# Scan steps of a two-layer diffusion backbone reordered: projections spread over all steps of a group, states one step ahead and last in their steps, modulation weights in a buffer of their own

### What is the reference?

```python
def even_layer(x, cond, h0f, h0b, p):
    shift, scale, gate = adaln(cond, p["ada_w"], p["ada_b"])
    h = x * (1 + scale) + shift
    proj = h @ p["w_in"]
    ya, hf, hb = ssd_mixer(proj[..., :A_IN], h0f, h0b, p)      # branch A
    yb = conformer_conv_mixer(proj[..., A_IN:], p)             # branch B
    y = jnp.concatenate([ya, yb], axis=-1) @ p["w_out"]
    return layer_norm(ALPHA * x + gate * y, p["ln_g"], p["ln_b"]), hf, hb

def ssd_mixer(pa, h0f, h0b, p):      # 4 groups of 4 heads, chunks of 128 tokens, both directions
    ...                              # xs, B, C = silu(conv4(projection)); dt = softplus(...)
    yf, hf = ssd_chunked_scan(xs, dtf, af, bm, cm, h0f)
    yb, hb = ssd_chunked_scan(rev(xs), rev(dtb), ab, rev(bm), rev(cm), h0b)
    y = yf + rev(yb) + a_d * xs
    y = y * silu(z);  y = rms_norm_per_group(y) * a_norm_w

def ssd_chunked_scan(...):
    cb = einsum("bcign,bcjgn->bcijg", cm, bm)
    y_diag = einsum("bcijg,bcijgr,bcjgrp->bcigrp", cb, lmat, xdt)
    chunk_states = einsum("bcjgn,bcjgr,bcjgrp->bcgrpn", bm, decay_end, xdt)
    h_final, h_in = lax.scan(lambda h, i: (h * i[0] + i[1], h), h0, (chunk_decay, chunk_states))
    y_off = einsum("bcign,bcigr,bcgrpn->bcigrp", cm, exp(acs), h_in)

def conformer_conv_mixer(pb, p):
    u = depthwise_conv31(val * sigmoid(glu_gate))
    return silu(layer_norm(u)) * silu(gate)
```

### What was edited?

The filler of a group is dealt out over the 12 steps of the group before it in another order, and the first `raw` of a group moves into step 11 of the group before that one. `first_states` and the first of `chunk_states` with a carried state move one step ahead (into step 11), and the remaining ones stand last in their steps, two a step. `in_order` moves from POOL to ACT; its input `ybP` lies in the weight slot `w1`'s upper half. The modulation weights of layer 1 no longer pass between the projection weights: blocks 0 and 1 go through a buffer of their own (`wx`), and all four are taken in steps 28, 32, 34 and 37. CB goes into the upper half of one of two `py` banks, after the decay exponents, and is written once `py` of two steps ago has been read. Loads of branch B's gate and tile are separate, the final states of a group are stored in two steps, `NORMS` has other steps, and the last output weights of layer 1 (`wout1 1 1`) load in group 5 of 16 in place of after group 15. `LUCK` seeds the search for buffer addresses. The mirrored reordering of ACT's loop, one bank pool and the order of some transfers on SP are left out of the diff below.

```diff
--- before
+++ after
@@ -24,12 +24,12 @@
 QOFF = [0, 34, 68]
 NPOS, XW = 196, 200
 NWT = 16
-LUCK = 22
+LUCK = 14
 ROFF = [2, 261, 520]
 RL = 1545
 CONVA = [(0, 0, 256), (259, 256, 256), (518, 512, 512), (518 + 512, 1024, 512)]
 
-BANKS = {"any": (0, 1, 2, 3, 4, 5, 6), "fill": (0, 1, 2), "CB": (3,), "seg0": (4,), "seg1": (5,), "po": (6,), "py": (7,)}
+BANKS = {"any": (0, 1, 2, 3, 4, 5, 6), "fill": (0, 1, 2), "seg0": (4,), "seg1": (5,), "po": (6,), "py": (3, 7)}
 
 SST = [(0, 1), (1, 0), (2, 3), (3, 2)] + [(4 + k, 11 - k) for k in range(7)]
 NS = 48
@@ -219,20 +219,22 @@
     tuB = A.buf("tuB", 512, F32, 9, 9)
     vst = {n: A.buf(n, k, F32, 8, 8) for n, k in (("vs1", 48), ("vs2", 48), ("vmean", 12), ("vmsq", 12), ("vvar", 12), ("vnmr", 12))}
 
-    We.append(kt(A.buf("We2", 8 * 512, BF16, 10, 10)))
+    We.append(kt(A.buf("We2", 8 * 512, BF16, 9, 10)))
     lnB = {1: [A.buf("ln%s1" % n, D, F32, 10, 10) for n in "gb"]}
     tmpb = {1: A.buf("tmpb1", D, F32, 10, 10)}
 
     Wo = [[kt(A.buf("Wo%d%d" % (h, nh), 8 * 512, BF16, 5, 7)) for nh in range(2)] for h in range(2)]
     ybT = {tb: kt(A.buf("ybT%d" % tb, 8 * 512, BF16, 6 if tb == 0 else 7, 7)) for tb in range(3)}
 
-    ybP = A.buf("ybP", 8 * NPOS, BF16, 4.2, 4.2).rearrange("p (q m) -> p q m", q=8)
+    ybP = wflat[1][:, 2048:2048 + 8 * NPOS].rearrange("p (q m) -> p q m", q=8)
     ybN = A.buf("ybN", NTOK, BF16, 4.2, 4.2)
     tmpb[0] = A.buf("tmpb0", D, F32, 6, 7)
     lnB[0] = [A.buf("ln%s0" % n, D, F32, 7, 8) for n in "gb"]
     bcl = [[A.buf("bcl%d_%d" % (k, r), 128, BF16, 6, 8) for r in range(2)] for k in range(8)]
 
     adabg = {0: tmpb[0], 1: A.buf("adabg1", D, F32, 8, 8)}
+
+    wx = A.buf("wx", 8 * 512, BF16, 4.2, 4.2)
 
     rhsA = A.buf("rhsA", NT * 512, BF16, 1, 6).rearrange("p (c r i) -> p c r i", c=NT, r=4)
     NL = A.buf("NL", NTOK, BF16, 0, 6)
@@ -342,7 +344,7 @@
     loads = {}
     for blk in range(4):
         loads["ada", 0, blk] = (block((wflat + adaw)[blk], 512), ada_d[0][blk])
-        loads["ada", 1, blk] = (block(wflat[0], 512), ada_d[1][blk])
+        loads["ada", 1, blk] = (block(wflat[0] if blk >= 2 else wx, 512), ada_d[1][blk])
     for ct in range(8):
         loads["glu", ct] = (block(wflat[ct % 2], 384), wglu_d[ct])
     for L in range(2):
@@ -381,7 +383,7 @@
         return ap.rearrange("p (m q) -> p q m", q=8)
 
 
-    NORMS = (5, 7, 11, 15, 17, 19, 20, 23)
+    NORMS = (1, 3, 6, 10, 13, 15, 18, 22)
 
     def halves(c):
 
@@ -391,7 +393,7 @@
 
     def z_steps(g):
 
-        return (3, 5, 7, 8) if g < 3 else (0, 1, 3, 5)
+        return (2, 4, 6, 7) if g < 3 else (0, 1, 3, 5)
 
 
     def pool_program(e):
@@ -453,15 +455,6 @@
             for c in range(4 * q, 4 * q + 4):
                 tt(rhsA[0:96, c, :, :], over_four(acS[0:96, csl(c)]), P("indh")[0:96].unsqueeze(2).broadcast_to([96, 4, 128]), ALU.mult,
                    ("rhsA", c), "rhsA_pool")
-
-        def in_order(ct):
-
-            e.wait_ge(*M.at(("ybP", ct)))
-            if ct:
-                e.wait_ge(*M.at(("yn", ct - 1)))
-            for tb in range(3):
-                i = e.tensor_copy(tokens(ybN[:, tb * 512:(tb + 1) * 512], tb), places(ybP, tb, 0))
-            i.then_inc(*M.up("ybN_pool", ("ybN", ct)))
 
         for blk in range(4):
             load(("ada", 0, blk), ("w0", "w1", "aw0", "aw1")[blk])
@@ -511,24 +504,28 @@
             g, k = divmod(n, 12)
             if n + 1 < NS:
                 scale_skip(n + 1)
-            if k < 2:
-                for i in (8, 9) if k == 0 else (10,):
-                    scale_states(g, i)
+            if n == 0:
+                scale_states(0, 8)
+                scale_states(0, 9)
+            if k == 0:
+                scale_states(g, 10)
             if g < 3:
-                if k == 9:
+                if k == 7 and g < 2:
+                    load(("xbc", g + 2), "w0", ("w used", ("xbc", g + 1)))
+                if k == 8:
                     for i in range(4):
                         scale_states(g + 1, i)
                     load(("z", g + 1), "w1", ("w used", ("z", g)))
-                if k >= 10:
-                    for i in range(2 * k - 16, 2 * k - 14):
+                if k >= 9:
+                    for i in range(2 * k - 14, 2 * k - 12):
                         scale_states(g + 1, i)
-            if 25 <= n < 33:
-                in_order(n - 25)
-
-            if k == 8 and g < 3:
-                load(("ada", 1, g), "w0", ("w used", ("xbc", g + 1)))
-            if k == 10 and g < 2:
-                load(("xbc", g + 2), "w0", ("w used", ("ada", 1, g)))
+
+            if n == 25:
+                load(("ada", 1, 0), "wx", ("yb out", 6), ("yb out", 7))
+            if n == 29:
+                load(("ada", 1, 1), "wx", ("w used", ("ada", 1, 0)))
+            if n == 31:
+                load(("ada", 1, 2), "w0", ("w used", ("xbc", 3)))
             if n == 35:
                 load(("ada", 1, 3), "w0", ("w used", ("ada", 1, 2)))
             if n == 38:
@@ -562,7 +559,8 @@
                 load(("wout1", 0, 0), "we0", ("Kt", 3), ("gate", 1, 5, 1))
             if g == 4:
                 load(("wout1", 1, 0), "we1")
-        load(("wout1", 1, 1), "we2", ("w used", ("ug", 15)))
+            if g == 5:
+                load(("wout1", 1, 1), "we2")
 
 
     def sp_program(e):
@@ -611,12 +609,11 @@
                 e.dma_start(out=h0b[:, d, :, :], in_=h0_d["fb"[d]][g * 256:(g + 1) * 256, :].rearrange("(i p) n -> p i n", p=128)) \
                     .then_inc(*M.up("h0_in", ("h0", g), 16))
 
-        def store_states(g):
-            for s in range(2):
-                e.wait_ge(*M.at(("hio", g, s)))
-                for d in range(2):
-                    e.dma_start(out=ho_d["fb"[d]][s, g * 256:(g + 1) * 256, :].rearrange("(i p) n -> p i n", p=128), in_=hio[:, d, :, :]) \
-                        .then_inc(*M.up("h_out", ("ho", g, s), 16))
+        def store_states(g, s):
+            e.wait_ge(*M.at(("hio", g, s)))
+            for d in range(2):
+                e.dma_start(out=ho_d["fb"[d]][s, g * 256:(g + 1) * 256, :].rearrange("(i p) n -> p i n", p=128), in_=hio[:, d, :, :]) \
+                    .then_inc(*M.up("h_out", ("ho", g, s), 16))
 
         def load_normw(g):
             if g >= 2:
@@ -627,8 +624,12 @@
 
             e.wait_ge(*M.at(("Y out", ct)))
             if ct >= 2:
+                e.wait_ge(*M.at(("gated b", ct - 2)))
+            e.dma_start(out=Y[ct % 2], in_=by_block(Y_d[ct])).then_inc(*M.up("Yd_in%d" % (ct % 2), ("Yd", ct), 16))
+
+        def load_gate(ct):
+            if ct >= 2:
                 e.wait_ge(*M.at(("yb out", ct - 2)))
-            e.dma_start(out=Y[ct % 2], in_=by_block(Y_d[ct])).then_inc(*M.up("Yd_in%d" % (ct % 2), ("Yd", ct), 16))
             e.dma_start(out=Yg[ct % 2], in_=sgd_d[ct].rearrange("q (c b) m -> (q c) b m", b=8)).then_inc(*M.up("Yg_in%d" % (ct % 2), ("Yg", ct), 16))
 
         def store_norm(ct):
...
@@ -899,10 +909,6 @@
         def decays(n):
             g, k = divmod(n, 12)
             c = k
-            pc, _ = open_bank(("CB", n), ("MT", n), pool="CB")
-            if k == 0:
-                e.wait_ge(*M.at(("xa", g, 3, 3)))
-            e.matmul(pc[:, 0:128], BT[g % 2][:, csl(c)], CT[g % 2][:, csl(c)], start=True, stop=True).then_inc(*M.up("seg_mm", ("CB", n)))
             for d in range(2):
                 p, _ = open_bank(("seg", n, d), ("L", n, "fb"[d]), pool="seg%d" % d)
                 pr = p.rearrange("p (r i) -> p r i", r=4)
@@ -914,6 +920,11 @@
                 e.matmul(pr, indl[0:96, d * 4 + g, :], rhsA[0:96, c, :, :], start=False, stop=False)
                 e.matmul(pr, NL[0:96, csl(c)], ind32b[0:96, d * 16 + 4 * g:d * 16 + 4 * g + 4].unsqueeze(2).broadcast_to([96, 4, 128]),
                          start=False, stop=True).then_inc(*M.up("seg_mm", ("seg", n, d)))
+
+            pc, _ = open_bank(("py", n), ("py read", n), pool="py")
+            if k == 0:
+                e.wait_ge(*M.at(("xa", g, 3, 3)))
+            e.matmul(pc[:, 256:384], BT[g % 2][:, csl(c)], CT[g % 2][:, csl(c)], start=True, stop=True).then_inc(*M.up("seg_mm", ("CB", n)))
 
         def outputs(n):
             g, k = divmod(n, 12)
@@ -929,10 +940,10 @@
                     h = HINL[:, k2, hsl]
                 i = e.matmul(po[:, hsl], CT[g % 2][:, csl(c)], h, start=True, stop=True)
             i.then_inc(*M.up("y_mm", ("po", n)))
-            py, _ = open_bank(("py", n), ("yv", n), pool="py")
+            py = ps[M.at_bank(("py", n))]
             e.wait_ge(*M.at(("xD", n)))
+            e.wait_ge(*M.at(("MT", n)))
             e.matmul(py[:, 0:256], cb16["ident"], xD[n % 4], start=True, stop=False)
-            e.wait_ge(*M.at(("MT", n)))
             for r in range(4):
                 rsl = slice(r * 64, (r + 1) * 64)
                 i = e.matmul(py[:, rsl], MT[n % 2][:, r, :], x_tok[g % 2][:, c, rsl], start=False, stop=(r == 3))
@@ -999,52 +1010,48 @@
                 decays(n)
             if n < 2:
```

(175 more changed lines are left out.)

### What did one profiled run look like?

How to read it: one execution, slowest core, us unless ns; L and a number is a source line. 1 busy time by engine, 2 the same in 40 slices (tenths; PEclk the granted TensorE clock), 3 DMA queues, 4 the chain that set the end, 5 groups by cost and what they waited for, 6 DMA issues and landing times.

```text
span 1342.8 us, 19532 instructions; the slowest of 8 cores (1332.9 to 1342.8 us)
## 1 busy us (share of the span) xinstructions
PE 1029.2 (77%) x5788; PEld 532.9 (40%) x5788; DVE 793.1 (59%) x1131; ACT 565.1 (42%) x1107; POOL 331.5 (25%) x323
## 2 busy tenths in 40 slices
PE   0679888997865677566736587687797799999994
PEld 0444444554433233333414333343343344444441
DVE  5546777665557556856546564276333655555576
ACT  2334222464673567444625524255555111111454
POOL 1045335713032002325672200175300000000000
PEclk9998988998986888787968789799899899999997
DMA  9979856933034103412246770600233182222211
GB/s 176 252 148 113 135 88 94 151 112 81 1 86 100 66 22 107 108 52 72 52 97 122 130 169 0 220 1 1 55 71 63 34 151 50 49 48 39 73 79 78
DMA packets 58260, 119.02 MB, mean 89 GB/s; under 512 B 28464, under 2 KB 38448, under 8 KB 54064
## 3 DMA queue, kind: packets, MB, share of 16 engines
q0 software_dynamic: 8496, 47.39, 21.5%
q1 hardware_dynamic: 49664, 70.39, 20.6%
HBM read 133.29 MB, written 31.85 MB: 123 GB/s over the span
## 4 chain that ended last, share of the span: by engine, by line
PE 41%; DVE 20%; issue 12%; ACT 11%; DMA 11%; POOL 3%; DVEq 1%; SPq 1%; ACTq 0%; another core or an unknown queue 0%; POOLq 0%
PE ps L1098 12%; PE ps L794 7%; PE ps L1113 5%; DMA xres<-xin 4%; PE ps L838 3%; PE ps L959 3%; POOL ybN L463 3%; DVE vs L1897 3%; DMA yn<-ybN 2%; DVE yv L1448 2%; ACT V L1119 2%; PE ps L849 2%; ACT junk L1119 2%; PE ps L867 2%; ACT L1119 1%
## 5 line engine op out<-in xcount | busy, mean ns | idle before, releaser
L1098 PE MATMUL ps<-yaT,wslot 128*128 128x512 bf16 x768 | 168.9, 380 | 0.0
L794 PE MATMUL ps<-hT,wslot 128*128 128x512 bf16 x576 | 135.4, 397 | 29.0 <-ACT tsA L1119 11.1
L1119 ACT ACTIVATE tuA<-ps 128x512 f32<-128x512 f32 x96 | 57.3, 597 | 185.9 <-PE ps L1098 143.0
L838 PE MATMUL ps<-hT,wslot 128*128 128x512 bf16 x384 | 99.5, 413 | 22.4 <-DVE state L1448 21.9
L1098 PEld LDWEIGHTS ps<-yaT,wslot 128*128 128x128 bf16 x768 | 74.7, 98 | 87.7 <-issue 1.1
L1069 PE MATMUL ps<-wslot,yaT 128*128 128x512 bf16 x384 | 89.1, 393 | 14.8 <-ACT yaT L1119 7.7
L794 PEld LDWEIGHTS ps<-hT,wslot 128*128 128x128 bf16 x576 | 57.7, 101 | 104.7 <-issue 44.7
L405 POOL TENSOR_TENSOR wts<-m16h,wtab 128x640 bf16<-128x640 bf16 x64 | 83.4, 1334 | 62.8 <-DMA xs<-xres 53.8
L849 PE MATMUL ps<-rawpad,diagA 128*128 128x256 bf16 (+1 forms) x256 | 54.9, 355 | 40.5 <-DVE state L1448 12.9
L1119 ACT ACT_TABLE_LOAD x50 | 64.2, 1283 | 51.9 <-PE ps L1098 18.0
L1119 ACT ACTIVATE junk<-resid 128x1024 bf16<-128x1024 f32 x48 | 50.8, 1058 | 68.9 <-DVE resid L1456 66.7
(11 more groups left out here) (234 smaller groups left out, 2052.3 us busy)
## 6 DMA issues: line engine op xcount, KB each, us to landing
wslot<-ada POOLq DMA_DIRECT2D x10, 1024.0 KB, 11.6
wslot<-wug POOLq DMA_DIRECT2D x16, 512.0 KB, 5.1
Y<-Yc SPq DMA_DIRECT2D x8, 784.0 KB, 9.2
Y<-Y SPq DMA_DIRECT2D x8, 784.0 KB, 7.1
xres<-xin SPq DMA_DIRECT2D x12, 512.0 KB, 42.6
wslot<-wglu POOLq DMA_DIRECT2D x8, 768.0 KB, 16.7
yout<-resid SPq DMA_DIRECT2D x12, 512.0 KB, 2.6
xs<-xres SPq DMA_DIRECT2D x8, 512.0 KB, 8.9
```

The costliest lines, as they stand in the source:

```text
L794: i = e.matmul(p, w[:, k, j * 128:(j + 1) * 128], hT[:, k, tb * 512:(tb + 1) * 512], start=(k == 0), stop=(k == 7))
L838: i = e.matmul(p, w1[:, k, jt * 128:(jt + 1) * 128], hT[:, k, tb * 512:(tb + 1) * 512], start=(k == 0), stop=(k == 7))
L1098: i = e.matmul(p, w[:, k, j * 128:(j + 1) * 128], yaT[k // 2][:, k % 2, tb * 512:(tb + 1) * 512], start=(k == 0), stop=(k == 7))
L1119: return e.activation(out, in_, fn, **kw).then_inc(*M.up(sem, done))
```

### What were the times without the change?

| | before |
|---|---|
| time, median of 3 runs | 1349.9 us (1348.86 to 1350.2) |
| profiled execution: its time / span of its slowest core | 1344.32 us / 1342.8 us |
| spans of the 8 cores | 1332.9 to 1342.8 us |
| granted TensorE clock, mean of a core | 0.894 to 0.903 |
| PE, PE weight loads busy | 77%, 40% |
| DVE, ACT, POOL busy | 59%, 42%, 25% |
| chain that ended last, by engine | PE 41%, DVE 20%, issue 12%, ACT 11%, DMA 11%, POOL 3% |
| DMA | 119.02 MB, mean 89 GB/s |

### Faster or slower?

The edit hardly moved the run time (+0.37%).

The changed kernel takes 1352.82 us (median of 11 runs) against 1348.76 us for the kernel before (11 runs); the ratio is 1.0037, 95% interval 1.0019 to 1.0055. It is a little slower, where 1290 us were forecast. All ratios compare undisturbed runs alone: in some runs, such as one of the changed kernel at 1414.34 us, the cores of one die show a lower granted clock than the others and take longer.

What follows compares the result with a forecast made beforehand. The prediction held that the order of the work, not any engine, bounds the scan. It summed 52 us from the scan and 8 us from earlier output weights to 60 us, giving 1290 us, range 1262 to 1322 us.

Steps and rivals of the forecast that it cites:

- The waits at the group borders: At group borders projection weights queue behind modulation weights in one slot and the state chain heads the step; the change removes these waits.
- The floor of 9.0 us a step: Scan steps 2 to 6, taken as unhindered, give 9.0 us; over 35 steps, now 393.5 us, that would save 78 us.
- more changes between its functions: ACT in the scan: named with 24 added copies as a reason to count only part of the 78 us; no own size.
- two thirds: Share of the scan's 78 us counted as gain, 52 us, since filler is only spread and borders will not vanish.
- The POOL chain of 12.5 us a tile: Steps 25 to 32: POOL copies ybN in 7 us, waits about 5 us for a transfer, and holds back xD and every step.
- Room on ACT for the copies: In the scan ACT is busy 50 of 100 us, so it was said to have room for the copies.
- The load of the last weights: After the scan the output weights load earlier, so the 8.16 us the chain waits for them go entirely.
- The other side: CB heading PE's step waits for DVE's py read: 2.5 us in 36 filler steps loses 90 us, about 1354 us; slower, chance 0.05.

### Why was the prediction wrong?

The forecast was 1290 us, 60 us faster; measured was 1352.82 us, 0.37% slower. "py" is the product that ends a step on PE; the sums below are over the three groups, medians of 8 cores. Point by point:

- **The waits at the group borders** (projection weights queued behind modulation weights, the state chain ahead of the step) were to vanish with most of the gain. The border did shrink: its four steps went from 169.1 us in all to 97.1 us, 72.0 us gained. But 24.2 us of that is one step, the chunk states of the next group with their waits, which the change moved from the border into the steps ahead of it. The border's waits were also not the ones named first: in the first two groups PE waited there 18.5 and 20.3 us for DVE (states, final states, transposed copies) and 5.9 and 4.0 us for ACT, and in no case for projection weights; the one wait of PE for a transfer, 4.6 us in the third group, was for modulation weights.
- **The floor of 9.0 us a step was the failed step.** It came from steps 2 to 6 of the first group, read as steps with nothing in the way, and was applied to all 35, as if the new order cost nothing in them. Those steps were among the cheapest of the group: whole groups took 10.9, 11.8 and 10.9 us a step. Perhaps they were cheap because ACT and DVE could clear their queues during the waits at the border; that was not shown. The change filled the border, and the eight inner steps of each group grew from 233.5 to 304.5 us in all, 71.0 us lost, with PE's busy time in them nearly the same (61.7 and 63.2 us in the second group). Of the 71.0 us, 24.2 are the moved step and about 47 are steps that grew longer. The 35 steps took 393.4 us after 392.4 before, 11.2 us each. Even in the best run made here that computes everything (0.9792 of the kernel before), with branch B's steps moved, the states first and conv and raw nearly in the steps of the kernel before, they took 363.9 us, 10.4 each: 28 us gained where 52 were forecast.
- **The main cause of the outcome** is where branch B's work and the states were put. In the kernel before, branch B's silu stood in steps in which ACT runs other silus. The change put it, for four of the eight tiles, into steps without them, right before the conv steps, and ACT loads 58 function tables in place of 50; its gate and norm stood on DVE ahead of the state updates. Moving six of the eight steps by one, so that these silus share a table (and a gate and a norm leave a step with state updates), made the changed kernel 21 us faster; putting the states ahead of gate and norm, 11 us; both, 30 us, to 0.9813 of the kernel before (0.9797 to 0.983). These placements are what turned a gain of about 25 us into a small loss. Eight table loads are 10.3 us of ACT's time; how the rest of the 21 us divides was not parted further. None of the terms of the prediction counted them, though the diff changes the steps of the norms; "more changes between its functions" on ACT was among the reasons to count two thirds, without a price of its own.
- **The POOL chain of 12.5 us a tile** was said to hold back every step of 25 to 32; against 9.0 us a step that is 28 us in the eight steps. With only the copies moved to ACT, in the old order, the kernel got 4.7 us faster (0.9965, 0.9947 to 0.9983). PE waited for POOL once for 9.3 us and 10.9 us in all, not in every step, so the overlap was misread as well as the size: the groups without any copies took 10.9 and 11.8 us a step, and 12.5 us was hardly a delay. A stretch must be compared with its like in another group, not with the cheapest steps.
- **Room on ACT for the copies** was argued from 50 us busy in 100. It had the room on average and not in its queue: leaving most of the copies out of the kernel with norms and states moved gave another 8.4 us.
- **The load of the last weights** was priced at its 8.16 us in the chain of waits. PE waited 1.28 us for it; the rest ran beside other work and the wait for DVE. From the last gated projection to the end of the last output projection the time fell from 88.6 to 87.0 us (median of the cores). The term was mis-sized by a factor of five.
- **The other side was named with the wrong cause.** CB waiting at the head of the step for DVE was to cost 2.5 us a step in the worst case, which gave 1354 us. That this is near the measured time is a coincidence. The profile does show PE waiting 24.8 us there, but with CB back in a bank of its own nothing changed (1.0028 against 1.0037).

Open: with norms and states moved the inner steps take 278.9 us, with most copies left out as well 267.7, against 233.5 before. Of these last 34 us, 23 are the step of the chunk states that was moved into them; about 11 us are not explained. The order of conv and raw (nearly the old steps put back: no clear difference) and the banks of the conv (4.5 us, within the noise) do not explain them. It may be work of ACT and DVE that the border waits used to hide; that was not tried. CB in a bank of its own was tried only in the changed kernel, not with norms and states moved, where PE's wait at CB (26.5 us) is the largest that is left.

Of the table loads the trace shows 1283 ns each, 58 of them, 74.4 us in the whole kernel. The Trainium skill, page "ScalarE: Activation LUTs", section "What ACT_TABLE_LOAD costs", gives about 1283 ns for the load, and this trace agrees; it adds a drain of about 1380 ns, which no row here shows: a copy on ACT ends at 475.24 us, the load starts at 475.27 us, and the silu at 476.56 us.

### What carries over to other kernels?

A price per step must come from a whole period of the schedule, with all of its work: the cheapest steps of a period are no floor for the others. When stretches are compared before and after, the same work must lie in them; here a third of the shift between border and inner steps was one step that had crossed the line. When waits are removed from a program of several in-order engines, the next limit is the order on the busiest queues; look for work with its own function table, and for long elementwise work ahead of a short operation that another engine waits for. A transfer in the chain of waits is worth the idle time of the engine behind it, not its duration.

### What did the hardware show that was not expected?

- The copies that read 16-bit elements far apart (392 bytes) took 1.13 us on ACT for 128x512, both from the weight slot and from a buffer of its own, where ACT's copy of 128x512 16-bit elements from PSUM to `yaT` took 0.59 us; on POOL the same copies took 2.69 us. The cause was not tried. The Trainium skill, page "SBUF — State Buffer", section "Door 1: The DMA port swizzle (why `[64,N]` ≈ `[32,N]`)", says that each access which crosses to a new 16-byte line of SBUF pays a penalty; the rows point the same way.
- The granted clock of PE was lower where PE idled more: 0.85 in the inner and 0.76 in the border steps of the second group before (PE idle for 25 and 42% of them), 0.78 and 0.89 after (39 and 16%), while PE's busy time in the inner steps hardly changed. The levels are 1.2 and 2.4 GHz, so these are mixtures of both.
